# Output projection of the second block: last four units tile of rows by tile of rows, and the norm behind it split the same way

**Profile.** One profiled execution on the slowest core, in us unless ns is written; L12 is line 12 of the kernel. 1 busy time (PEld: TensorE's weight loads), 2 busy tenths in 40 slices (PEclk: granted clock), 3 DMA queues, 4 the chain that ended last, 5 costly groups with the idle time before them and its releaser, 6 DMA issues.

```text
span 867.0 us, 13206 instructions
## 1 busy us (share of the span) xinstructions
PE 839.0 (97%) x4803; PEld 737.2 (85%) x4803; DVE 590.9 (68%) x903; ACT 443.6 (51%) x695; POOL 52.0 (6%) x67
## 2 busy tenths in 40 slices
PE   5999999999999999997999999999998999999996
PEld 5888888889999999875988888888887999999995
DVE  4756665868788777887867986665676755456555
ACT  5646666457555555566644446545444444444432
POOL 4000000102000000301100000011000000000000
PEclk9999999999999999999999999999999999999999
DMA  8864344597999999541665564545544556655631
GB/s 266 302 172 128 115 122 142 162 363 289 375 323 328 327 330 328 181 119 56 217 196 146 169 200 129 152 148 170 185 128 141 170 171 196 192 193 159 204 121 49
DMA packets 87623, 170.45 MB, mean 197 GB/s; under 512 B 7152, under 2 KB 34008, under 8 KB 87584
## 3 DMA queue, kind: packets, MB, share of 16 engines
q1 hardware_dynamic: 82272, 142.63, 51.3%
q0 software_dynamic: 5312, 27.30, 9.2%
HBM read 168.84 MB, written 1.05 MB: 196 GB/s over the span
## 4 chain that ended last, share of the span: by engine, by line
PE 89%; DVE 4%; ACT 2%; issue 2%; SPq 1%; DMA 1%; POOL 0%; DVEq 0%; POOLq 0%; ACTq 0%
PE B L1473 19%; PE B L1475 19%; PE B L1474 18%; PE B L1500 8%; PE B L1499 8%; PE B L1498 8%; PE B L1530 2%; PE B L1549 1%; ACT w_hi L536 1%; DVE w_lo L915 1%; PE B L1751 1%; PE B L1538 1%; PE B L1627 1%; ACT Z L579 1%; SPq L411 1%
## 5 line engine op out<-in xcount | busy, mean ns | idle before, releaser
L915 DVE TENSOR_TENSOR w_lo<-raw,w_hi 128x1024 fp32r<-128x1024 f32 (+3 forms) x156 | 187.1, 1210 | 83.5 <-ACT w_hi L536 82.2
L1473 PE MATMUL B<-w_hi,xT_hi 128*128 128x512 f32 (+3 forms) x584 | 230.4, 395 | 2.6 <-DVE w_lo L915 2.5
L1475 PE MATMUL B<-w_hi,xT_lo 128*128 128x512 f32 (+3 forms) x584 | 223.8, 383 | 0.0
L1474 PE MATMUL B<-w_lo,xT_hi 128*128 128x512 f32 (+3 forms) x584 | 223.5, 383 | 0.0
L536 ACT ACTIVATE w_hi<-raw 128x1024 fp32r<-128x1024 f32 (+3 forms) x156 | 158.9, 1030 | 92.3 <-PE B L1475 83.2
L1473 PEld LDWEIGHTS B<-w_hi,xT_hi 128*128 128x128 f32 x584 | 110.6, 189 | 23.0 <-issue 2.8
L1475 PEld LDWEIGHTS B<-w_hi,xT_lo 128*128 128x128 f32 x584 | 110.3, 189 | 21.3
L1474 PEld LDWEIGHTS B<-w_lo,xT_hi 128*128 128x128 f32 x584 | 110.6, 189 | 19.2
L1433 DVE TENSOR_TENSOR w_lo<-raw,w_hi 128x1024 fp32r<-128x1024 f32 x60 | 72.4, 1223 | 47.1 <-ACT w_hi L882 46.9
L1498 PE MATMUL B<-xT_hi,w_hi 128*128 128x256 f32 x352 | 99.7, 283 | 0.0
L1500 PE MATMUL B<-xT_hi,w_lo 128*128 128x256 f32 x352 | 99.6, 283 | 0.0
(11 more groups left out here) (217 smaller groups left out, 1149.9 us busy)
## 6 DMA issues: line engine op xcount, KB each, us to landing
raw<-in_w_in_dram SPq DMA_DIRECT2D x84, 512.0 KB, 3.7
raw<-in_w_ff_dram SPq DMA_DIRECT2D x64, 512.0 KB, 6.4
Z<-in_w_ada_dram POOLq DMA_DIRECT2D x32, 768.0 KB, 7.6
raw<-in_w_ffn_gate_dram SPq DMA_DIRECT2D x44, 256.0 KB, 3.3
raw<-in_w_ffn_up_dram SPq DMA_DIRECT2D x44, 256.0 KB, 3.8
raw<-in_w_ffn_down_dram SPq DMA_DIRECT2D x20, 512.0 KB, 3.6
raw<-in_w_mix_out_dram SPq DMA_DIRECT2D x8, 512.0 KB, 3.7
raw<-in_w_ple_gate_dram SPq DMA_DIRECT2D x8, 512.0 KB, 4.3
```

The lines of the kernel that those rows point to most:

```text
L915: nc.vector.tensor_tensor(w_lo[:, u % SPLIT, :, 0:n], raw[:, st.slot[u], :, 0:n], w_hi[:, u % SPLIT, :, 0:n].bitcast(F32), ALU.subtract).t ...
L1473: nc.tensor.matmul(bank, xh, wh, start=start, stop=False)
L1474: nc.tensor.matmul(bank, xh, wl, start=False, stop=False)
L1475: return nc.tensor.matmul(bank, xl, wh, start=False, stop=stop)
```

**Timings so far.**

| what | before |
|---|---|
| time, median of 3 runs | 869.22 us (869.1 to 870.05) |
| profiled execution, its time | 868.65 us |
| profiled execution, its span | 867.0 us |
| TensorE busy | 839.0 us, 97% of the span |
| VectorE busy | 590.9 us, 68% |
| ScalarE busy | 443.6 us, 51% |
| GpSimd busy | 52.0 us, 6% |

**Computes.**

```python
merged = jax.nn.sigmoid(ga) * y_a + jax.nn.sigmoid(gb) * y_r
x = x + gate1 * jnp.dot(merged, w_out)                       # output projection, residual

h2 = _rmsnorm(x, norm2_w) * (1.0 + scale2) + shift2          # norm over the 1024 columns of a row
ffn = jnp.dot(jax.nn.silu(jnp.dot(h2, w_ffn_gate)) * jnp.dot(h2, w_ffn_up), w_ffn_down)
x = x + gate2 * ffn
```

**Change tried.** The last four units of the projection are multiplied for the first tile of rows, then for the second. The buffers of these units are given back in the second pass. The addition to the residual, the squares, the mean square, the root and the diagonal are done for the first tile, then for the second, and the splits of the first two feed-forward units stand between them in another order. The transposes run by tile. The final norm's root keeps its form, with its count one higher.

```diff
 (GpSimd)
-            root(5)
-            for t in range(TILES):
-                root(6, 1, t, t + 1)
+            for k in (5, 6):
+                for t in range(TILES):
+                    root(k, 1, t, t + 1)
 (ScalarE)
-            split_to(U_WO + 5 + AHEAD)
-            squares(5, 0, sem("h_done"), 13)
             split_to(U_WO + 7)
-            squares(5, 1, sem("h_done"), 15)
+            for half in range(2):
+                squares(5, half, sem("h_done"), 13 + half, tiles=(0,))
+            split_to(U_FN)
+            squares(5, 0, sem("h_done"), 14, tiles=(1,))
             split_to(U_FN + 1)
+            squares(5, 1, sem("h_done"), 15, tiles=(1,))
 (VectorE)
+            def mean_square_of(k, t, count):
+
+                dve.wait_ge(sem("squares"), count)
+                nc.vector.scalar_tensor_tensor(ms[:, k, t:t + 1], sq[:, k, 0, t:t + 1], EPS, sq[:, k, 1, t:t + 1], ALU.add,
+                                               ALU.add).then_inc(sem("ms_done"), 1)
...
-            def scaled_identity(k, roots):
+            def scaled_identity(k, roots, tiles=range(TILES)):
...
-            split_to(U_WO + 5 + AHEAD)
+            split_to(U_WO + 7)
+            for half in range(2):
+                dve.wait_ge(sem("last_first_tile"), 3 + half)
+                add_gated(0, half, 4 + 2 * half, 0, half)
+            mean_square_of(5, 0, 22)
+            scaled_identity(5, 5, (0,))
+            split_to(U_FN)
             dve.wait_ge(units_used, U_WO + 6)
-            for t in range(TILES):
-                add_gated(t, 0, 4 + t, 0, t)
-            split_to(U_WO + 7)
-            dve.wait_ge(sem("last_first_tile"), 3)
-            add_gated(0, 1, 6, 0, 2)
+            add_gated(1, 0, 5, 0, 2)
+            split_to(U_FN + 1)
             dve.wait_ge(units_used, U_WO + 8)
             add_gated(1, 1, 7, 0, 3)
-            mean_square(5, 24).then_inc(sem("ms_done"), 1)
-            scaled_identity(5, 5)
-            split_to(U_FN + 1)
+            mean_square_of(5, 1, 24)
+            scaled_identity(5, 6, (1,))
             wide_lo_affine((2, 3), xT_hi, xT_lo, 0, gate_a2, ada_col[:, 16:24], 8)
 (TensorE)
-            for i, (half, kp) in enumerate(SQUARE):
+            for i, (half, kp) in enumerate(SQUARE[0:4]):
...
-            pe.wait_ge(sem("h_done"), 16)
-            normed_T((2, 3), h, 0, 2)
-            normed_T((4, 5), h, 1, None)
+            for t in range(TILES):
+                rows = slice(t * P, (t + 1) * P)
+                for i, (half, kp) in enumerate(SQUARE[4:8], 4):
+                    u = U_WO + i
+                    if t == 0:
+                        if half == 0:
+                            pe.wait_ge(sem("wt_lo"), 20 + kp + 1)
+                        pe.wait_ge(lo_done, u + 1)
+                    for kk in range(2):
+                        k = 2 * kp + kk
+                        m = mm3(B[:, 4 + 2 * half + t, :], sT_hi[:, k, rows], sT_lo[:, k, rows], w_hi[:, u % SPLIT, kk, :], w_lo[:, u % SPLIT, kk, :],
+                                False, kp == 3 and kk == 1)
+                    if t:
+                        m.then_inc(units_used, 1)
+                    elif kp == 3:
+                        m.then_inc(sem("last_first_tile"), 1)
+
+            for t in range(TILES):
+                pe.wait_ge(sem("h_done"), 14 + 2 * t)
+                pe.wait_ge(sem("rstd_id"), 3 + t)
+                for i, b in enumerate((2, 3, 4, 5)):
+                    if t == 0 and b == 5:
+                        pe.wait_ge(sem("h_done"), 15)
+                    for kk in range(2):
+                        k = 2 * i + kk
+                        m = nc.tensor.matmul(B[:, b, kk * SEQ + t * P:kk * SEQ + (t + 1) * P], h[:, t, k * P:(k + 1) * P],
+                                             rstd_id[:, t, :], start=True, stop=True)
+                    if t:
+                        m.then_inc(sem("wt_done"), 1)
```

More of the change, by code:

```diff
@@ L1198, in _ @@
             nc.vector.scalar_tensor_tensor(ms[:, 4, :], ms[:, 3, :], EPS, ms[:, 4, :], ALU.mult, ALU.add).then_inc(sem("ms_done"), 1)
-            def scaled_identity(k, roots):
+            def scaled_identity(k, roots, tiles=range(TILES)):
                 dve.wait_ge(sem("rstd_done"), roots)
-                for t in range(TILES):
+                for t in tiles:
                     nc.vector.tensor_scalar(rstd_id[:, t, :], ident, rstd[:, k, t:t + 1], None, ALU.mult).then_inc(sem("rstd_id"), 1)
@@ L1396, in _ @@
             wide_lo((0, 1), sT_hi, sT_lo, 4)
-            split_to(U_WO + 5 + AHEAD)
-            dve.wait_ge(units_used, U_WO + 6)
-            for t in range(TILES):
-                add_gated(t, 0, 4 + t, 0, t)
-            split_to(U_WO + 7)
-            dve.wait_ge(sem("last_first_tile"), 3)
-            add_gated(0, 1, 6, 0, 2)
+            split_to(U_WO + 7)
[5 more added lines that the diff above has]
+            split_to(U_FN)
+            dve.wait_ge(units_used, U_WO + 6)
+            add_gated(1, 0, 5, 0, 2)
+            split_to(U_FN + 1)
             dve.wait_ge(units_used, U_WO + 8)
             add_gated(1, 1, 7, 0, 3)
-            mean_square(5, 24).then_inc(sem("ms_done"), 1)
-            scaled_identity(5, 5)
-            split_to(U_FN + 1)
+            mean_square_of(5, 1, 24)
+            scaled_identity(5, 6, (1,))
             wide_lo_affine((2, 3), xT_hi, xT_lo, 0, gate_a2, ada_col[:, 16:24], 8)
@@ L1444, in _ @@
             split_to(U_END - 1)
[L1445 to L1448, removed]
             def final_norm(t):
-                dve.wait_ge(sem("rstd_done"), 6 + t)
+                dve.wait_ge(sem("rstd_done"), 7 + t)
                 for half in range(2):
@@ L1459, in _ @@
                     if t and half:
-                        final_mean_square(0)
+                        mean_square_of(6, 0, 26)
                     dve.wait_ge(sem("ffn_out"), 2 * t + half + 1)
@@ L1464, in _ @@
             final_norm(0)
-            final_mean_square(1)
+            mean_square_of(6, 1, 28)
             final_norm(1)
@@ L1853, in _ @@
                 pe.wait_ge(lo_done, U_WO + i + 1)
[L1854 to L1857, removed]
+                unit_pair(U_WO + i, sT_hi, sT_lo, 2 * kp, (4 + 2 * half, 5 + 2 * half), kp == 0, False)
                 if i == 1:
```

**Outcome.** Change in run time: +0.17%.

| what | before | after |
|---|---|---|
| time, median of 12 runs each | 869.36 us (868.33 to 870.68) | 870.93 us (869.65 to 871.79) |
| ratio to the kernel before | | 1.0017, 95% interval 1.0010 to 1.0025 |
| profiled execution, time / span | 868.65 / 867.0 us | 871.67 / 870.0 us |
| TensorE busy | 839.0 us | 841.0 us |

The kernel became slower by 0.17%: the ratio times 869.36 us is 1.5 us, between 0.9 and 2.2 us.

A forecast was written before the change was run, and what follows sets the result against it. TensorE was taken to bound the kernel except in one 3.6 us hole; a longer second-tile chain and half clock would start feed-forward products 1.9 to 2.1 us later, carried through to 871.2 us, range 870.1 to 872.2.

The forecast's parts named there:

- the first tile's 16 transposes fill part of the hole: Between the projection's last product and the second tile's transposes: 16 transposes run at full clock, from 662.5 to about 664.
- VectorE waits for ScalarE's upper half, then makes the lower half, then adds: In the second tile's chain: wait to 665.1, lower half to 666.35, last add to 667.75, identity used at about 669.95.
- TensorE falls to half clock, and 16 transposes take 3.5 to 3.75 us: At the second tile's transposes, after TensorE idles some 6 us: about 3.5 to 3.75 us instead of half of 5.44.
- everything behind carries the shift through: From the feed-forward products on, starting near 673.6: TensorE bounds the rest, which keeps the delay of 1.9 to 2.1 us.
- The other side: If the second unit's split did not hold the last add: second transposes from 666.2 to near 669.7, kernel 867.3 us.
- The chances: For the whole kernel's time: faster by over 0.2% 0.09, within 0.2% 0.28, slower by over 0.2% 0.63.

**Why the prediction was right.**

The forecast was 871.2 us with a range of 870.1 to 872.2, and slower; measured were 870.93 us against 869.36, a ratio of 1.0017 (1.0010 to 1.0025).

**The main cause** is an instruction order. The change puts the split of the second feed-forward unit (its upper half written by ScalarE, its lower half by VectorE) into the middle of the second tile's chain of addition, square, root and diagonal: on VectorE the lower half stands ahead of the last add to the residual, and on ScalarE the upper half stands behind a square of the same tile. The last add therefore began 3.68 us after the start of the projection's last product, instead of 0.43 us. With that split alone moved behind the norm, and all the rest of the change kept, the last add came at 0.71 us and the kernel took 867.84 us, ratio 0.9989 (0.9980 to 0.9998) to the kernel before. With that split alone put ahead of the last add in the kernel before, it took 872.45 us, ratio 1.0038 (1.0024 to 1.0052). That is the cause taken out and put in by itself, and the time followed both ways.

**Step: the first tile's 16 transposes fill part of the hole,** the time in which TensorE is idle between the projection's last product and the transposes of the normed rows. This held: they ran in 1.95 us (some 1.5 in the forecast) directly behind the last product, at the full clock. What the tile order and the norm by tile are worth together shows where the split is out of the way: by the ratio 0.9989, 1.0 us under the kernel before (0.2 to 1.7).

**Step: VectorE waits for ScalarE's upper half, then makes the lower half, then adds.** This held, link by link: 1.74 us of waiting and 1.23 us of work. With only ScalarE's upper half moved ahead of the square the wait was gone, the work stayed, and the kernel took 869.44 us, ratio 1.0002 (0.9993 to 1.0011). In the profiles the first feed-forward product comes 1.65 us later by the work and another 1.83 us by the wait, the fall of the clock included; the timed ratios differ by 1.1 and 1.3 us, with about 1 us of uncertainty in each. The sum was mis-sized only a little: the second tile's transposes began 7.14 us after the start of the last product, where the forecast of 669.95 less 662.13 makes 7.82. Some 0.5 of these 0.68 us lie ahead of the end of the last add, where the links each came out a little shorter. The rest lies between that add and the transposes: the square, root and diagonal of one tile took 2.04 us there, where the forecast used the 2.2 us of two tiles.

The Trainium skill, page "TensorE: Matmul & The Clock Gate", section "Architectural detail: the array is 16× 32×32, not 1× 128×128", says that ScalarE and VectorE take their queues strictly first in, first out. This trace agrees: the last product ended at 663.39 us, and VectorE sat idle from 663.80 to 665.54 us in front of the split, with the last add next behind it in its program.

**Step: TensorE falls to half clock, and 16 transposes take 3.5 to 3.75 us.** The size held for the profiled execution: granted clock 0.50, 3.75 us. The path did not: the forecast lets the feed-forward products start when these transposes end, but they wait for the first four transposes (1.21 us) and then for ScalarE's and VectorE's conversion of that bank (1.03, 1.01 and 0.70 us), 4.12 us in all. So the clock costs less than it seems. With products of zeros in the hole the 16 transposes took 2.02 us at a clock of 1.00, the first four 0.70 us, and the first feed-forward product came 0.51 us earlier; the kernel still took 870.62 us, ratio 1.0017. With the split moved behind the norm that product came 3.48 us earlier than in the changed kernel: 2.97 us by the earlier start of the transposes, and the same 0.51 us behind it. The clock is a consequence of the hole, and the smaller part.

**Step: everything behind carries the shift through.** This held: from the first feed-forward product to the end of the span it is 195.6 us in the profile of the kernel before, and 195.7 to 195.8 us in those of the changed kernel and of the four made from the two. The stage's own shifts and the timed differences agree within their intervals: the first feed-forward product moved by +2.00 us in the changed kernel (timed +1.5), -1.48 us with the split behind the norm (timed -1.0), +0.17 us with the upper half earlier (timed +0.2) and +2.91 us for the kernel before with the split ahead (timed +3.3); the timed numbers are the ratios times 869 us.

That the profile's +2.00 us meets the forecast 1.9 to 2.1 us so closely is partly luck. The transposes began 0.68 us earlier than forecast; the first feed-forward product came 4.12 us after their start instead of 3.65; and the forecast counted from 671.64 us in the kernel before, where that product began at 671.39. The three nearly cancel.

**The other side** in the forecast, 867.3 us if the split did not hold the last add, is what the kernel with the split behind the norm shows: 867.84 us. Its transposes began 4.17 us after the last product (4.07 in the forecast) and took 2.02 us instead of 3.5, yet the first feed-forward product still came 3.61 us after their start, because of the conversion.

**The chances** leaned to a loss over 0.2% (0.63 against 0.28 for within); the measured 0.17% lies just within, and its interval reaches to both sides of that bound, so the likelier of the two did not come, narrowly. The profile's +2.00 us would be 0.23%. Part of what separates it from the timed 1.5 us may be that the profiled executions are no average ones: the kernel before was profiled at a mean clock of 0.995, where the median of 27 other runs is 0.991, and the changed one at 0.990, the lowest of its runs. Some of that lower clock lies in the first block, at some 410 us, and so not in the 2.00 us; that these vary from run to run is argued, and not shown.

**What to carry to other kernels.**

Cutting a serial chain into two pieces paid here only with nothing else slipped between the pieces. Before such a cut, list, for each engine, what stands in its program between the release of the last piece and its last instruction, and price all of it. Work that is not needed yet (here a split whose product came some microseconds later) belongs where its engine would wait anyway, behind the diagonal or beside the transposes, and a reordering on one engine has to be followed on every engine that shares its chain. A dose in steps (split behind, half of it earlier, split ahead in the old kernel) tells such a cause from the change it came with at the cost of a few lines.

**What the runs showed of the hardware.**

How much half clock follows a hole differed with the hole, in single profiled executions. After 2.00 us of idle TensorE the 16 transposes ran at the full clock, after 3.13 us mostly at half. The windows of the run with the split behind the norm (hole, then transposes):

```profile
664.66:666.66 2.00, 0.00 (x1) 0.03 (x1) 0.59 (x3) 1.65 (x3) 0.56 (x1) 1.00 0.20 68
666.66:668.68 2.02, 2.02 (x16) 1.83 (x16) 1.17 (x2) 1.24 (x3) 0.00 (x0) 1.00 0.03 8
```

and of the run with only the upper half earlier:

```profile
664.41:667.54 3.13, 0.00 (x0) 0.03 (x1) 1.50 (x4) 0.72 (x2) 0.56 (x1) 0.91 0.65 211
667.54:670.92 3.38, 3.38 (x16) 3.19 (x16) 1.00 (x3) 2.09 (x5) 0.00 (x0) 0.58 0.02 5
```

A longer hole need not mean more half clock: in the kernel before, 32 transposes took 5.44 us after 3.68 us of idling, and with the split put ahead of the last add they took 5.42 us after 6.61 us.

The mean granted clock also differs between runs of one kernel, and the time with it: the kernel before ran at 0.989 to 0.995, with a median of 870.06 us in its 4 runs at 0.989 and of 868.89 us in its 10 runs at 0.993 or more. With the split behind the norm, 3 of 11 runs were at 0.989 and took 869.19 to 869.56 us, the others 867.10 to 868.45 us. Compared at like clocks it is still the faster one, by 0.5 us at 0.989 (medians 869.54 and 870.06 us) and by 1.15 us at 0.993 or more (867.74 and 868.89 us). With the products of zeros all runs were at 0.994 to 0.996 and within 1.2 us of each other, against 2.9 us for the kernel before. The Trainium skill, page "TensorE: Matmul & The Clock Gate", section "What you observe", says that the moment at which the clock rises varies from run to run; these runs' clocks are in keeping with that. The six profiles show one place of it, in the first block and untouched by any of the edits: 32 transposes at about 410 us, after a hole of 4.16 or 4.17 us in each, took 5.43 or 5.44 us in five of them and 6.39 us in the changed kernel's. From 414 to 416 us the granted clock was 0.57 there and 1.00 in the kernel before.

Products of a block of zeros were enough to keep the clock up: with 4.46 us of them in the hole of 5.21 us it stayed at 1.00.
